# Sums of squares added on VectorE ahead of TensorE, and two gate rows from one product with padded weights

### Which function is being tuned?

```python
def rms_norm(x, g):
    xf = x.astype(jnp.float32)
    y = xf * lax.rsqrt(jnp.mean(xf * xf, axis=-1, keepdims=True) + EPS)
    return (y * g.astype(jnp.float32)).astype(x.dtype)
...
# first block, two layers: 256 tokens, 1024 features
h = rms_norm(x, norm_mix_g[l])
z = h @ w_in[l]           # among its columns: 4 of i_pre, 4 of f_pre
ig = i_pre.astype(jnp.float32) + b_i.astype(jnp.float32)
fg = f_pre.astype(jnp.float32) + b_f.astype(jnp.float32)
...
h2 = rms_norm(x, norm_ffn_g[l])
# layer 0: SwiGLU; layer 1: 8 experts, two for each token, by
logits = (x2 @ router_w).astype(jnp.float32) + router_b.astype(jnp.float32)
...
# second block: final norm of the first, then SwiGLU, hybrid mixer, SwiGLU,
# each after an RMS norm, and a final norm
```

### What was edited?

Two additions on VectorE fold the four tiles that are left of a norm's squares into one, and TensorE sums this one. The last norm of all keeps its four. The router's sum is changed likewise, with its additions placed after the loop over the output product. The weights of the two gate rows are laid into 36 columns (4, 28 zeros, 4), so that one product gives one gate in partitions 0 to 3 and the other in 32 to 35.

```diff
-        wif = sb("wif", [P, 2, KD, 8])
+        wif = sb("wif", [P, 2, KD, 36])
...
-        lg = sb("lg", [P, 14, TT, EXPERTS])
+        lg = sb("lg", [P, 10, TT, EXPERTS])
...
             def norm_sum(n):
...
-                for k in (0, 1, 6, 7):
-                    if k == 6:
-                        pe.wait_ge(squares, 4 * n + 4)
-                    mm = pe.matmul(b[:, 0:T], ones, s[:, k, :], start=(k == 0), stop=(k == 7))
+                if n == N_FINALB:
+                    for k in (0, 1, 6, 7):
+                        if k == 6:
+                            pe.wait_ge(squares, 4 * n + 4)
+                        mm = pe.matmul(b[:, 0:T], ones, s[:, k, :], start=(k == 0), stop=(k == 7))
+                else:
+                    mm = pe.matmul(b[:, 0:T], ones, s[:, 0, :], start=True, stop=True)
                 mm.then_inc(bank_full, 1)
...
             def late_sums(*norms):
                 for at_, n in enumerate(norms):
                     pe.wait_ge(sq_sum, n + 1)
-                    pe.wait_ge(squares, 4 * n + 4)
-                    for k in (0, 1, 6, 7):
-                        mm = pe.matmul(S[:, at_, 0:T], ones, SQ[n][:, k, :], start=(k == 0), stop=(k == 7))
+                    mm = pe.matmul(S[:, at_, 0:T], ones, SQ[n][:, 0, :], start=True, stop=True)
                 mm.then_inc(sums_full, 1)
...
                 b = bank("if", l)
-                for m in range(2):
-                    for k in range(KD):
-                        mm = pe.matmul(b[0:4, m * T:(m + 1) * T], wif[:, l, k, 4 * m:4 * m + 4], hT[:, k, :],
-                                       start=(k == 0), stop=(k == KD - 1))
+                for k in range(KD):
+                    mm = pe.matmul(b[0:36, 0:T], wif[:, l, k, :], hT[:, k, :], start=(k == 0), stop=(k == KD - 1))
...
             pe.wait_ge(sq_sum, N_MOE + 1)
-            pe.wait_ge(squares, 4 * N_MOE + 4)
             for m in range(TT):
-                for k in (0, 1, 6, 7):
-                    mm = pe.matmul(b[:, m:m + 1], sq[:, k, m * P:(m + 1) * P], ones[:, 0:1], start=(k == 0), stop=(k == 7))
+                mm = pe.matmul(b[:, m:m + 1], sq[:, 0, m * P:(m + 1) * P], ones[:, 0:1], start=True, stop=True)
...
                 dve.wait_ge(squares, 4 * n + 3)
-                dve.tensor_tensor(first, first, third, ALU.add).then_inc(sq_sum, 1)
+                if n == N_FINALB:
+                    dve.tensor_tensor(first, first, third, ALU.add).then_inc(sq_sum, 1)
+                    return
+                step(dve.tensor_tensor(first, first, third, ALU.add))
+                if n != N_MOE:
+                    last_sums(n)
+
+            def last_sums(n):
+                s = SQ[n]
+                dve.wait_ge(squares, 4 * n + 4)
+                step(dve.tensor_tensor(s[:, 0:2, :], s[:, 0:2, :], s[:, 6:8, :], ALU.add))
+                dve.tensor_tensor(s[:, 0, :], s[:, 0, :], s[:, 1, :], ALU.add).then_inc(sq_sum, 1)
...
-                dve.tensor_scalar(f_, b[0:4, T:2 * T], bf, None, ALU.add).then_inc(freed("if", l), 1)
+                dve.tensor_scalar(f_, b[32:36, 0:T], bf, None, ALU.add).then_inc(freed("if", l), 1)
...
                     moe_low(main, 0, 2 * q + 1)
+            last_sums(N_MOE)
             evacuated(dve, "nsum", N_MOE)
...
-        "wif": w_in[:, :, 4096:4104].reshape(2, KD, P, 8).transpose(2, 0, 1, 3),
+        "wif": np.concatenate([w_in[:, :, 4096:4100], np.zeros((2, D, 28), np.float32), w_in[:, :, 4100:4104]], axis=2)
+        .reshape(2, KD, P, 36).transpose(2, 0, 1, 3),
```

### What does the profiler show before the change?

The page is one execution under the profiler, slowest core; times in us unless marked ns, Lnnn a source line. Parts: engine busy times, 40 slices in busy tenths (PEclk is TensorE's granted clock), DMA queues, the critical chain, the costliest instruction groups (busy, mean ns, idle before and its releaser), DMA issues. The chain is left out here.

```text
span 2849.4 us, 44175 instructions
## 1 busy us (share of the span) xinstructions
PE 2803.9 (98%) x18422; PEld 2559.1 (90%) x18422; DVE 2094.1 (73%) x2421; ACT 1674.8 (59%) x2022; POOL 64.0 (2%) x68
## 2 busy tenths in 40 slices
PE   7999999999999999999999999999999999999998
PEld 7999999999999997888888888888889999789998
DVE  6577686655477686999999999999977564735664
ACT  4366654434366655777778777877864344444443
POOL 1000200002000200000000000000000000000000
PEclk9999999999999997999999999999999999999999
DMA  7444455555444455999999999999955577224552
GB/s 265 148 140 145 167 187 198 186 181 183 141 148 148 163 185 190 373 345 355 361 345 374 343 361 356 354 366 344 374 203 193 183 180 198 74 75 163 178 181 86
DMA packets 93432, 650.97 MB, mean 228 GB/s; under 512 B 10307, under 2 KB 13635, under 8 KB 15144
## 3 DMA queue, kind: packets, MB, share of 16 engines
q1 hardware_dynamic: 91616, 643.93, 63.9%
q10 hardware_dynamic: 1608, 4.11, 0.4%
HBM read 646.57 MB, written 1.44 MB: 227 GB/s over the span
## 5 line engine op out<-in xcount | busy, mean ns | idle before, releaser
L867 PE MATMUL O<-parts,parts 128*128 128x256 f32 x3360 | 954.2, 284 | 22.2 <-DVE parts L2054 16.4
L868 PE MATMUL O<-parts,parts 128*128 128x256 f32 x3360 | 948.7, 282 | 0.0
L1448 ACT ACTIVATE parts<-ring 128x1024 fp32r<-128x1024 f32 x492 | 517.5, 1058 | 661.1 <-PE O L869 533.2
L2504 DVE TENSOR_TENSOR parts<-ring,parts 128x1024 fp32r<-128x1024 f32 x672 | 815.0, 1223 | 79.7 <-ACT parts L1771 34.0
L1771 ACT ACTIVATE parts<-ring 128x1024 fp32r<-128x1024 f32 x672 | 711.1, 1061 | 207.4 <-PE O L1280 138.7
L2054 DVE TENSOR_TENSOR parts<-ring,parts 128x1024 fp32r<-128x1024 f32 x396 | 488.6, 1240 | 395.7 <-ACT parts L1448 395.1
L869 PE MATMUL O<-parts,parts 128*128 128x256 f32 x2592 | 733.7, 283 | 0.0
L867 PEld LDWEIGHTS O<-parts,parts 128*128 128x128 f32 x3360 | 642.0, 191 | 34.0 <-DVE parts L2054 16.8
L868 PEld LDWEIGHTS O<-parts,parts 128*128 128x128 f32 x3360 | 639.4, 190 | 0.5
L869 PEld LDWEIGHTS O<-parts,parts 128*128 128x128 f32 x2592 | 496.5, 192 | 0.0
L1278 PE MATMUL O<-parts,parts 128*128 128x512 f32 x896 | 352.2, 393 | 1.5 <-issue 1.5
(11 more groups left out here) (325 smaller groups left out, 3217.5 us busy)
## 6 DMA issues: line engine op xcount, KB each, us to landing
ring<-in_moe_w SPq DMA_DIRECT2D x336, 1024.0 KB, 5.0
ring<-in_ffn_w SPq DMA_DIRECT2D x108, 1024.0 KB, 4.9
ring<-in_w_in SPq DMA_DIRECT2D x96, 1024.0 KB, 4.9
ring<-in_w_kv SPq DMA_DIRECT2D x16, 1024.0 KB, 6.8
ring<-in_w_out SPq DMA_DIRECT2D x12, 1024.0 KB, 4.9
ring<-in_w_br_rg SPq DMA_DIRECT2D x8, 1024.0 KB, 4.9
ring<-in_w_br_xa SPq DMA_DIRECT2D x8, 1024.0 KB, 4.9
ring<-in_w_br_ml SPq DMA_DIRECT2D x8, 1024.0 KB, 4.8
```

The costliest lines, as they stand in the source:

```text
L867: pe.matmul(out, hi, x_hi, start=start, stop=False, skip_group_check=True)
L868: pe.matmul(out, hi, x_lo, start=False, stop=False, skip_group_check=True)
L1448: act.activation(part(h, "w_hi"), half_of_unit(h), ACT.Copy).then_inc(w_hi, 1)
L2504: dve.tensor_tensor(moe_w["w_lo"][h % NWE], ring[:, u % NS, (h % 2) * 1024:(h % 2 + 1) * 1024], moe_w["w_hi"][h % NWE], ALU.subtract).then ...
```

### What were the times without the change?

| | |
|---|---|
| median of 3 runs | 2851.13 us (2850.37 to 2851.97) |
| profiled execution, its own time | 2851.18 us |
| its span | 2849.4 us |
| TensorE busy | 2803.9 us, 98% |
| VectorE busy | 2094.1 us, 73% |
| ScalarE busy | 1674.8 us, 59% |
| norm sums, L852 and L861 | 24 and 40 records, 0.379 us each by the modelled end |
| gate rows, L1107 | 64 records, 0.379 us |
| router's sum, L1182 | 16 records, 0.352 us |
| TensorE's idle time before L867, ended by VectorE's split L2054 | 16.4 us in 7 waits, the longest 13.9 us |
| 110 to 130 us | TensorE busy 20.00 us, VectorE 9.06 us |
| 1064 to 1090 us (router) | TensorE busy 21.82 us, granted clock 0.67 |

### What did the forecast say?

TensorE was taken to set the pace nearly everywhere the change acts. Gate rows 7.0, seven norms 9.2 and router 2.1 made 18.3 us, less 1.5 for waits: 2834.3 us; predicted 2834.5 us, range 2829.5 to 2841.

### Did it help?

New time over old: 0.9964, so close to no change.

| | before | after |
|---|---|---|
| median | 2851.97 us (7 runs, 2849.99 to 2855.58) | 2841.5 us (7 runs, 2838.9 to 2845.4) |
| ratio of the times | | 0.9964, 95% interval 0.9954 to 0.9973 |
| profiled execution, span | 2849.4 us | 2840.1 us |
| TensorE busy | 2803.9 us | 2786.7 us |
| VectorE busy | 2094.1 us | 2102.9 us |

The kernel became 10.5 us faster by the medians. 16.6 us were forecast (from the 2851.13 us known then to 2834.5 us, range 2829.5 to 2841), so the time lies just above the range. TensorE's busy time fell by 17.2 us and the span by 9.3 us. The rest is in waits that were not there before.

The account below looks back on a forecast made before the run.

Parts of the forecast that it names:

- The gate rows: Gate rows of both layers: one product in place of two leaves 16 of 32 records, 3.5 us a layer, 7.0 in all.
- A norm's sum: At a norm's sum of squares on TensorE: six records fewer of 8 save 1.3 us.
- Seven norms at that price: Seven norms' sums, five followed by a late product and two not: 9.2 us saved, VectorE's additions free unless TensorE waits.
- The router's sum: Sum ahead of the routing: 3.5 us of records become 0.9, after two VectorE additions; ScalarE's root comes 2.1 us earlier.
- 1.5 us for all of TensorE's waits: Whole kernel: added VectorE work and the gates' larger load cost TensorE 1.5 us, as three halves of weights are split ahead.
- a matmul taken from TensorE's stream shortens the run: Nearly everywhere the change acts: TensorE's products follow without a gap, so fewer matmuls mean less time; savings together 18.3 us.

### Why was the prediction right in its direction and wrong in its size?

The main cause of the gain is that TensorE has fewer fp32 records to work off where it sets the pace (a record is a matmul's row in the trace, and a full fp32 matmul has two). The gate rows' product alone, 16 records less in each of two layers, put TensorE 6.7 us ahead and made the kernel 5.2 us faster by the medians (2846.28 against 2851.43 us). The shortened sums alone put it 6.7 us ahead too and made the kernel 2.7 us faster (2848.75 us). The whole change made it 10.5 us faster, 2841.5 against 2851.97 us. Forecast were 16.6 us.

The forecast's sum was 7.0 us for the gate rows, 9.2 for seven norms and 2.1 for the router, less 1.5 for waits. In the profiled execution three of the seven norms brought nothing (3.9 us less), and 6.3 us were lost in one stretch of some 100 us, from 2299 us of the kernel before on, in which sixteen transfers of the second block's bias rows run between those of the weights. That leaves 8.1 us. Another 1.5 us came from the granted clock, which fell to half at 2230 us before and stayed full there after the change, which was not in the forecast. It stayed full in six of seven traces with shortened sums and fell in all four with the sums as before; why is open. Together that is 9.6 us, and 9.3 were measured between the spans.

**The gate rows, forecast 7.0 us: right.** One product in place of two was to save 3.5 us in each layer. With the gate rows alone changed, the lead (how much earlier TensorE starts the same matmul than in the kernel before) was 3.35 us after the first layer's and 6.68 us after the second's. The larger load at the start cost 0.1 us. The Trainium skill, page "TensorE: Matmul & The Clock Gate", section "LDWEIGHTS (loading the stationary operand)", has the time of a weight load grow with its columns. The traces agree in direction: a record's load took 0.087 us with 4 columns and 0.113 with 36. It stayed hidden: a record took 0.223 us of TensorE's stream and 0.219 with 4 columns.

**A norm's sum, forecast 1.3 us: right where VectorE is ahead.** Six records fewer at 0.219 us were to save it. After the first SwiGLU's norm it was 1.29 us, and the same at the second layer's mixer norm (5.0 to 6.3 us of lead) and at two norms of the second block (13.05 to 14.35 us, and 8.0 to 9.3).

**Seven norms at that price, 9.2 us: the first step that failed.** The prediction took VectorE's additions to be free, as VectorE has idle time. Three of the seven norms brought next to nothing, 3.9 us of the 9.2.

At the first norm TensorE gained 1.3 us by the sum (1.5 us ahead) and had lost it 15 us later. Its next products need low parts that GpSimd makes from the normed tile; GpSimd ended them at 68.67 us before (59.98 + 8.69) and at 68.43 us after (58.48 + 9.95):

```profile
58.48 9.95 POOL L1963 TENSOR_TENSOR parts<-arena,parts 128x256 fp32r<-128x256 f32 x8 [57.97 <-ACT parts L1523]
```

It began 1.5 us sooner and took 1.3 us longer. In all traces these eight subtractions took 9.95 or 9.96 us where the first norm was changed, and 8.68 to 8.70 where it was as before. Beside them two of VectorE's splits took 1.70 and 1.58 us, and before the change one took 1.71 and the others 1.2, as elsewhere. So the two engines probably slowed each other; that was not tried by itself.

At the two norms ahead of the second block, VectorE could start its additions only behind ScalarE's squares and two splits. It now makes eight in a row where it made four. TensorE's two sums in the kernel before:

```profile
2109.03 3.61 PE L861 MATMUL S<-arena,mats 128*128 128x256 f32 x16
2112.29 0.47 PE L867 MATMUL O<-parts,parts 128*128 128x256 f32 x1
```

The end of VectorE's additions and TensorE's sums in the changed kernel:

```profile
2097.45 0.43 DVE L2022 TENSOR_TENSOR arena<-arena 128x256 f32<-128x256 f32 x1
...
2099.96 0.42 DVE L2022 TENSOR_TENSOR arena<-arena 128x256 f32<-128x256 f32 x1
```

```profile
2097.93 0.70 PE L862 MATMUL S<-arena,mats 128*128 128x256 f32 x2 [0.40 <-DVE arena L2022]
2100.44 0.70 PE L862 MATMUL S<-arena,mats 128*128 128x256 f32 x2 [1.81 <-DVE arena L2022]
2100.79 0.47 PE L868 MATMUL O<-parts,parts 128*128 128x256 f32 x1
```

Before the change the next product started 3.26 us after the first of the sixteen records. Now TensorE would be free at 2097.37 us (its last product ahead starts at 2097.25, one step of 0.12 us earlier), and the next product starts 3.4 us later. TensorE works less and waits 2.2 us. With these two and the first norm put back to four matmuls each, the kernel took 2837.23 and 2837.66 us in two sets of runs, not slower than the changed kernel's 2841.5 and 2840.59. With the two alone put back it took 2840.99.

**The router's sum, forecast 2.1 us with two additions of VectorE ahead of it: right.** It was 2.0: TensorE's sum fell from 3.55 to 0.99 us and waits 0.43 us for VectorE's addition of 0.43 us, estimated at 0.45.

**1.5 us for all of TensorE's waits, as "a matmul taken from TensorE's stream shortens the run" and weights are split ahead: the second step that failed, and the larger one.** I read it from TensorE's waits, where the stretch of the bias rows showed 0.3 us and looked like any other. But ScalarE, which makes the weights' high parts two steps ahead of TensorE, already waited 8.3 us for weights there, in two waits, and the DMA engines were 0.93 busy. Nothing was left between a late landing and TensorE. In the profiled execution TensorE entered the stretch 14.4 us ahead and left it 8.0 us ahead, with 4.6 us of waits and one fall of the granted clock to half for 3.4 us. In the one trace with the bias rows carried in long packets TensorE did not wait there at all, and the changed kernel's span was 13.9 us under that of the kernel before with the same long rows.

TensorE's lead by itself is not what made the weights late. With the gate rows alone changed, the first three weight transfers after the stretch's first bias transfers were issued 6.61 us earlier than before, exactly TensorE's lead, since a released slot of the ring starts them. Yet one unit issued at the same place landed 32.3 us after its issue in place of 27.7. The shortened norm's sum at 2305 us does tighten the supply, since it lies inside the stretch: behind it TensorE asks for weights that were already issued 1.3 us sooner.

**What stays open.** That the stretch is at the DMA's limit is shown by ScalarE's waits for weights, 8.3 us before and 19.0 after the change, and by the DMA engines' busy share of 0.93 before. How much it takes varies from execution to execution: 2.2 and 4.6 us of waits in two traces of the changed kernel, 0.2 and 3.1 in two of the one with three norms as before. The two traces of the kernel before had 0.3 and 0.0. The seven traces with the change or a part of it, with short rows, had 0.2 to 4.8 us, one of them (2.6 us) with the very instructions of the kernel before in that stretch. What makes the DMA engines slower in one execution than in another, and whether a changed kernel makes that likelier or two traces of the kernel before were luck, these runs don't tell. The medians don't settle it. Counting the lead at the stretch's start and, where the sums are changed, 1.3 us for the norm behind it, the gate rows alone, the sums alone, the changed kernel twice and the one with two norms as before gained 1.5 to 5.3 us less by their medians. The one with three norms as before gained 14.5 and 14.6 us, where 14.0 and 14.4 were to be had. With long rows, where no trace showed a loss, the medians still give 11.8 us, 2.4 less than the lead counted so. Whether putting the three norms back gains the 3 to 4 us by which the medians differ is open too; the intervals overlap.

### What carries over to other kernels?

Work taken from the engine that sets the pace can be lost again where a supplier has no slack: before adding up such savings, look along the whole supply chain (transfer, high part, low part, product) for stretches where an engine two steps upstream already waits for a DMA, even if the pace-setting engine itself shows no wait. Moving additions to a second engine is free where that engine runs ahead, and worth nothing where it is handed its data just before the result is due; that is decided for each place by what comes ahead of it in the second engine's order. Padding weights so that two narrow products share one stream of data was a clean gain on TensorE: a record with 256 streamed columns took 0.22 us with 4 and with 36 columns of weights.

### What was not expected of the hardware?

The kernels with short rows have the same transfers in the same order in the bias rows' stretch. They brought thirteen weight units and the bias transfers between them in 99.3 to 105.4 us (short rows, nine traces) from one trace to another, with 93 to 98 us of busy time of the sixteen DMA engines in it. What a trace lost there was still missing at the end: with the gate rows alone the lead was 3.4 us at 2400 us and at the end.

One product of 36 output rows was as quick as one of 4, 0.22 us a record.

Behind the second of two breaks of 2.2 and 2.0 us in TensorE's work, 8 us apart, the granted clock was at the lower level for 3.4 us, so these waits cost 1.7 us more than their own length. In another trace of the same kernel, with 2.2 us of waits in all in that stretch, it did not fall there.
